# Regrouping the block stages beside the expert gathers of a two-layer hybrid backbone

### What does this kernel compute?

```python
q = (xb @ w_q).reshape(T, PEER_HEADS, 2, PEER_QDIM // 2)
s = jnp.einsum('thpd,hpkd->thpk', q, sub_keys)
s_top, i_top = lax.top_k(s, 16)
cand = s_top[:, :, 0, :, None] + s_top[:, :, 1, None, :]
best, pos = lax.top_k(cand.reshape(T, 8, 256), 16)
experts = jnp.take_along_axis(cand_idx.reshape(T, 8, -1), pos, axis=-1)
act = gelu(einsum('thkd,td->thk', u_tab[experts], xb))
return einsum('thk,thkd->td', softmax(best) * act, v_tab[experts])
```

### What does the change do?

Only the lists of stages differ. In layer 0 the stages of places 3, 4 and 5, which ran together, become those of places 3 and 4 together and then of place 5 alone; in layer 1 those of places 2 and 3 together become place 2 and then place 3. The new stages have larger paces. A stage of the list loads its own weight chunks, and a latent F stage also its five broadcast rows.

```diff
@@ -63,10 +63,10 @@
           (("C", 0, (4, 5)), ("M", 0, (5 * MG, 6 * MG))), ("F", 0, (0,))],
          [(("I", 1, (3,)), ("K", 1, ())), ("D", 1, (0,)), ("F", 1, (0,))]]
 BESIDE = [[("G", 0, (0,)), ("D", 0, (5,)), ("F", 0, (1,)), ("G", 0, (1,), 0.4), ("I", 0, (0, 1, 2, 3)), (("D", 0, (0,)), ("T", 0, (0, 1, 2, 3))),
-           ("C", 0, (0, 1, 2, 3)), ("P", 0, (2,)), ("F", 0, (2,)), ("G", 0, (2,), 0.4), ("D", 0, (1, 2, 3)), ("W", 0, (18,)), ("F", 0, (3, 4, 5)),
-           ("G", 0, (3, 4, 5)), ("M", 1, (0, 6 * MG), 3), ("L", 1, ()), ("I", 1, (4, 5)), ("W", 0, (45,)), ("I", 1, (0, 1, 2)), ("T", 1, (0, 1)), ("C", 1, (0, 1))],
-          [("G", 1, (0,)), ("R", 1, (3,)), (("D", 1, (1,)), ("T", 1, (2, 3))), ("C", 1, (2, 3)), ("F", 1, (1,)), ("G", 1, (1,), 0.5), ("D", 1, (2, 3), 0.5),
-           ("F", 1, (2, 3), 0.3), ("G", 1, (2, 3))]]
+           ("C", 0, (0, 1, 2, 3)), ("P", 0, (2,)), ("F", 0, (2,)), ("G", 0, (2,), 0.4), ("D", 0, (1, 2), 0.5), ("W", 0, (18,)), ("F", 0, (3, 4), 0.3),
+           ("G", 0, (3, 4), 0.3), ("D", 0, (3,), 0.7), ("F", 0, (5,), 0.7), ("G", 0, (5,), 1), ("M", 1, (0, 6 * MG), 3), ("L", 1, ()), ("I", 1, (4, 5)), ("W", 0, (45,)), ("I", 1, (0, 1, 2)), ("T", 1, (0, 1)), ("C", 1, (0, 1))],
+          [("G", 1, (0,)), ("R", 1, (3,)), (("D", 1, (1,)), ("T", 1, (2, 3))), ("C", 1, (2, 3)), ("F", 1, (1,)), ("G", 1, (1,), 0.5), ("D", 1, (2,), 0.6), ("F", 1, (2,), 0.6), ("G", 1, (2,), 1), ("D", 1, (3,), 0.7), ("F", 1, (3,), 0.7),
+           ("G", 1, (3,), 1)]]
 
 
 class Chain:
```

### What did one profiled run look like?

The page is one execution under the profiler, slowest core; times in us unless marked ns, Lnnn a source line. Parts: engine busy times, 40 slices in busy tenths (PEclk is TensorE's granted clock), DMA queues, the critical chain, the costliest instruction groups (busy, mean ns, idle before and its releaser), DMA issues. The chain is left out here.

```text
span 4323.8 us, 37918 instructions
## 1 busy us (share of the span) xinstructions
PE 2864.2 (66%) x11866; PEld 1304.8 (30%) x11866; DVE 2872.7 (66%) x6975; ACT 825.6 (19%) x1949; POOL 2844.7 (66%) x2575
## 2 busy tenths in 40 slices
PE   7756797668878755555565777655676775555556
PEld 5444463244433311111111434532433341111111
DVE  2697778687688965666656642886776885656651
ACT  3211333213411110110111313131132110100100
POOL 0056677767777777777777671356677767777775
PEclk8867898688999977777766898877899896766778
DMA  7789999999999999999999993779999999999998
GB/s 236 251 300 395 362 371 340 368 396 356 366 380 376 371 409 409 409 409 409 383 383 371 346 345 126 227 261 392 390 385 387 383 364 373 379 387 373 381 389 334
DMA packets 535877, 1542.94 MB, mean 357 GB/s; under 512 B 78326, under 2 KB 188640, under 8 KB 535680
## 3 DMA queue, kind: packets, MB, share of 16 engines
q0 software_dynamic: 369568, 1345.63, 81.3%
q1 hardware_dynamic: 166112, 194.89, 13.3%
HBM read 1538.18 MB, written 2.16 MB: 356 GB/s over the span
## 5 line engine op out<-in xcount | busy, mean ns | idle before, releaser
L1323 PE MATMUL PS<-arena,spread 128*32 128x512 f32 x5120 | 1568.1, 760 | 1013.2 <-DMA arena<-in_peer_v_dram,turned_i 999.2
L1693 DVE CUSTOM_DVE_ANT_0 arena<-arena,H2V 128x1024 f32<-128x1024 f32 x1280 | 1537.3, 1223 | 885.9 <-DMA arena<-in_peer_u_dram,lists 876.7
L681 POOL DMA_INDIRECT arena<-in_peer_u_dram,lists x1280 | 1422.8, 1112 | 895.9 <-issue 365.8
L695 POOL DMA_INDIRECT arena<-in_peer_v_dram,turned_i x1280 | 1414.6, 1105 | 529.6 <-issue 341.8
L1323 PEld LDWEIGHTS PS<-arena,spread 128*32 128x32 f32 x5120 | 314.2, 125 | 2071.6 <-issue 2037.2
L1273 PE MATMUL PS<-hTl,arena 128*128 128x128 f32 (+2 forms) x1280 | 266.2, 374 | 60.6 <-DMA arena<-in_peer_w_q_dram 58.9
L720 ACT ACTIVATE arena<-PS 128x128 f32<-128x128 f32 (+3 forms) x246 | 113.2, 461 | 778.9 <-PE PS L1273 587.0
L1273 PEld LDWEIGHTS PS<-hTl,arena 128*128 128x128 f32 x1280 | 213.2, 224 | 104.0 <-DMA arena<-in_peer_w_q_dram 63.0
L1091 PE MATMUL PS<-arena 128*128 128x256 f32 x784 | 191.4, 402 | 39.5 <-DMA arena<-in_w_in_dram 31.7
L720 ACT ACTIVATE spread<-turned_w 32x16 f32<-32x16 f32 x320 | 71.9, 225 | 667.2 <-DVE turned_w L1709 632.7
L1091 PEld LDWEIGHTS PS<-arena 128*128 128x128 f32 x784 | 154.2, 201 | 83.8 <-DMA arena<-in_w_in_dram 33.7
(11 more groups left out here) (170 smaller groups left out, 2752.0 us busy)
## 6 DMA issues: line engine op xcount, KB each, us to landing
arena<-in_peer_w_q_dram SPq DMA_DIRECT2D x56, 1024.0 KB, 16.7
arena<-in_w_mod_dram SPq DMA_DIRECT2D x48, 1024.0 KB, 9.2
arena<-in_w_out_dram SPq DMA_DIRECT2D x28, 1024.0 KB, 17.3
arena<-in_w_in_dram SPq DMA_DIRECT2D x21, 1024.0 KB, 11.9
arena<-in_peer_u_dram,lists POOLq DMA_INDIRECT x1280, 7.2
arena<-in_peer_v_dram,turned_i POOLq DMA_INDIRECT x1280, 7.1
arena<-modd SPq DMA_DIRECT2D x21, 512.0 KB, 8.9
arena<-in_w_in_dram SPq DMA_DIRECT2D x32, 256.0 KB, 7.6
```

Of the source, the lines that this page charges most:

```text
L681: pool.indirect_dma_start(uring[:, slot, :], None, a["peer_u"], bass.IndirectOffsetOnAxis(ap=idx[:, column:column + 1], axis=0)).then_inc( ...
L695: pool.indirect_dma_start(vring[:, slot, :], None, a["peer_v"], bass.IndirectOffsetOnAxis(ap=turned_i[:, pair % TKS, i:i + 1], axis=0)).th ...
L1323: mm = pe.matmul(PS[WIN * c:WIN * (c + 1), j, :], spread[:, i * WIN:(i + 1) * WIN], vring[:, slot, j * 512:(j + 1) * 512], start=(pair % P ...
L1693: dve.tensor_tensor_reduce(uring[:, n % UR, :], uring[:, n % UR, :], x, 1.0, 0.0, ALU.mult, ALU.add, actv[:, col:col + 1]).then_inc(S["g_u ...
```

### How long did it take before?

| | |
|---|---|
| Time, median of 3 runs | 4315.22 us (4306.8 to 4335.4) |
| Profiled execution | 4325.82 us, span 4323.8 us |
| Busy share of the span | PE 66%, DVE 66%, POOL 66%, ACT 19% |
| DMA | 1542.94 MB, mean 357 GB/s |
| Gather queue (q0), share of 16 engines | 81.3% (1345.63 MB) |
| Weight and row queue (q1), share of 16 engines | 13.3% (194.89 MB) |
| w_q chunks | 56 of 1024 KB, median 16.7 us to landing |
| w_out chunks | 28 of 1024 KB, median 17.3 us to landing |
| modulation weight chunks | 48 of 1024 KB, median 9.2 us to landing |

### Faster or slower?

The edit cost 2.0% of the run time.

The changed kernel took 4409.68 us (median of 9 runs, 4381.72 to 4425.37) against 4320.28 us (10 runs of the kernel before): a ratio of 1.0203, 95% interval 1.0175 to 1.0231. The profiled execution took 4412.73 us, its span is 4410.9 us, 87.1 us more than before.

What follows compares the result with a forecast made beforehand. It took GpSimd's row gathers and the DMA serving them to bound the two long stretches where the change acts. Loads 38, less 15 of waits, plus 25 at the seam made 48 us: predicted 4360 us, range 4300 to 4410 us.

Steps and rivals of the forecast that it cites:

- 38 us for some 30 MB of loads: Both layers: added passes over w_out, w_q and broadcast rows cost 38 us, between 30 us and 73 us.
- 15 us given back by thinner waits of GpSimd: Layer 1's crowded stretch: spreading gives back 15 us of the 27.3 us GpSimd waits for its rings; little in layer 0.
- 25 us at the seam between the layers: End of layer 0: layer 1's taps and convolution fall behind layer 0's last epilogue, no gathers beside them; 25 us or more.
- the slack: Layer 0's list at the wait for head 45: the spare time there before the change, forecast to be gone after it.
- about 20 slots late: Layer 0's list: place 5's own stages move the modulation stage and the rest of the list about 20 slots later.
- or more: Seam: about 60 taps at 0.4 us plus the convolution behind layer 0's last epilogue, put at 25 us or more.
- the cheap rate: Gather stretches: near 1 us per MB, from 69 gathers per 100 us beside modulation weights against 72 without; 30 us in all.

### Why was the prediction right in direction and wrong in size?

The prediction had the change slower, at 4360 us, by a sum of three terms: 38 us for some 30 MB of loads, 15 us given back by thinner waits of GpSimd, and 25 us at the seam between the layers. It took 4409.68 us, the upper end of the range. Two terms failed: the seam cost about 50 us and not 25, and the 15 us did not come back. The 38 us for the loads came out, in part by luck.

**The main cause is the seam: the list of stages, which the engines step through beside the gathers, ends too late in layer 0, and that costs about 50 us, not 25.** Layer 0 has heads 0 to 47, layer 1 heads 48 to 79. In the kernel before, with nothing changed but the wait ahead of layer 1's projection moved from head 45 to head 48, the kernel took 56.5 us more (4370.84 against 4314.33 us), with no load and no stage added. In the changed kernel the delay against the kernel before grows from -1.1 us at head 45 to +50.9 us at layer 1's first gather. In the two kernels that have layer 0's change but an early list, with modulation at pace 2 or without the spreading, nothing is lost between these heads (-9.9 and -0.2 us).

The prediction named this mechanism and saw that the slack was gone. It counted the list as about 20 slots late; in the trace the modulation stage starts 269.5 us later (1790.0 instead of 1520.5 us), near six heads of 8 slots, and the projection of the latent blocks 80.6 us later, as the wait for head 45 had held it back before. And it priced only the taps, 60 at 0.4 us or 24 us, and left the convolution as "or more". The taps took 23.8 us as forecast. But taps and convolution came ahead of layer 0's last epilogue and not behind it, and between the taps and the convolution's statistics VectorE stood still for 20.6 us. TensorE had layer 0's last sums to do first and waited 21.55 us for gathered rows, because GpSimd was held for 22.65 us at one gather until the taps were through. So the epilogue began 46.5 us later, and the first list of experts of layer 1 came 50.9 us later. An estimate: in the run with the later wait, where no gather was held, the epilogue began 6.5 us after the end of the taps; by that it would have begun near 2649 us here, 27 us late, which is the forecast's 25. No run takes the hold away by itself. The run with the later wait lost as much without a hold because its projection ended 16 us later still.

**The thinner waits gave nothing back.** GpSimd waits where VectorE has not yet freed a buffer for the next u rows. The prediction counted on 15 us of these ring waits in layer 1, read from a window from 3330 to 3600 us. There they fell from 27.3 to 14.2 us. But the stages had been stretched, and from 3600 to 4200 us the changed kernel waits 13.3 us where the kernel before waits none: 27.5 us in all. With layer 1's change alone they come to 30.1 us. Only with the weight loads of place 3's own stages cut to an eighth do they fall, to 13.1 us. So the gain and the loads were not two separate terms: the loads ate the gain.

**In layer 1 the loss is the loads.** The prediction had a net of 4 us here, 19 us of loads less the 15 us. Layer 1's change alone took 22.6 us more than the kernel before it was timed with (interval 16 to 35 us). With seven eighths of place 3's weights not loaded, and every stage left in its place, it took 4319.64 against 4319.47 us, no different. So 11.0 MB were worth 22.4 us, 2.0 us per MB, with an interval of some 12 us either way. Per MB of all 15.2 MB added in layer 1 the 22.6 us are 1.5 us; the forecast had 38 us for 30 MB, under 1.3. In 500 us over these stages GpSimd started 328 gathers with the full loads and 347 with the thin ones, at 392 and 389 GB/s: the weights pushed gathers out. The Trainium skill's page "SBUF — State Buffer", section "SBUF: two separate sides", gives the DMA side of SBUF about 436 GB/s; the pages of both kernels agree in so far as none of their slices goes above 410 GB/s.

**In layer 0 the loads cost what the place makes them cost.** With layer 0's change alone the kernel took 71.8 us more. Less the 56.5 us of the late list, some 15 us are left for 15.2 MB, an estimate that takes the two to add up. With the same loads and no spreading the loop lost 34.8 us by head 28, the seam lost nothing, and the kernel took 47.2 us more. With the spreading kept and modulation at pace 2 it took 37.0 us more. So layer 0 has two ways to pay for the second pass over its weights, in the loop or at the seam, and the spread list chose the dearer; ending the list early wins back 25 to 35 us of the 72, not all of it.

**Why the 38 us are luck in part.** Some 15 us in layer 0 and 22.6 us in layer 1 make 38 us. But the same 15 MB cost layer 0 between 15 and 47 us by where they stood. And the cheap rate was read beside modulation weights, where 409 GB/s moved and chunks landed in 9.2 us; with chunks of w_q in their place 387 GB/s moved, and these land in about 17 us.

**What stays open.** In the profiled execution of the changed kernel layer 1 lost 36.2 us, in that of layer 1's change alone from the first gather to the end 20.5 us. Kernels with layer 1 untouched differ there by 4.5 to 13.9 us from the kernel before, so single executions do not settle these 16 us. The parts add up in the medians (71.8 + 22.6 = 94.4 beside 89.4 us), and the changed kernel's times spread over 44 us. How much of the seam the held gather is worth stays open too: it stands in the kernel before as well, where TensorE waited 15.6 us.

### What carries over to other kernels?

Splitting a stage that loads its own weights doubles those loads. In a loop whose DMA share already stands at 1.0 they push out the gathers; here they cost from 1 to 3 us per MB by where they stood, so price them by a row with loads of the same form, and give a range. A wait read in a window can move out of it when stages are stretched: sum it over the whole stretch before and after, and do not count it as given back while loads are added beside it. Before stretching stages along a loop, follow the list to its end: add up the slots, see which later stage loses its slack, and price the whole chain that then falls behind the loop, with the waits between its links. A run that moves nothing but a wait shows that price with no other change.

### What did the runs show of the hardware that was not expected?

One gather took 22.65 us to issue, where its neighbours take 0.94 us. GpSimd's timeline of the changed kernel:

```profile
2618.83 1.17 POOL L695 DMA_INDIRECT arena<-in_peer_v_dram,turned_i  x1 [0.30 <-issue]
2620.30 22.65 POOL L695 DMA_INDIRECT arena<-in_peer_v_dram,turned_i  x1 [0.30 <-issue]
2643.25 0.93 POOL L695 DMA_INDIRECT arena<-in_peer_v_dram,turned_i  x1 [0.30 <-issue]
```

VectorE ran 60 taps of two SBUF inputs back to back from 2618.31 to 2642.14 us, and the gather ended at 2642.95. In the kernel before one of 19.22 us stands at 2549.85 and ends 0.8 us after the taps too. Seven of the eight kernels have one such gather, of 18.9 to 22.7 us, each ending 0.8 us after the taps; the eighth is the run with the later wait, where the gathers were through before the taps. So the hold is not new with the change. But it stands on the changed kernel's path: TensorE waited 21.55 us for the rows behind it, and layer 0's last epilogue came after these sums.

The Trainium skill's page "SBUF — State Buffer", section "SBUF: two separate sides", tells of a port pair that VectorE and GpSimd share as an exclusive lock, held for a whole instruction. The traces agree in that the gather goes on as soon as the taps are through. They differ in the length: one tap takes 0.4 us, and the hold lasted over more than 50 of them, while the gather at 2618.83 us, inside the same chain, passed in 1.17 us. Which part of the issue is held, no run here shows.
